# ScalarE as a third issuer of the value pages in a fused decoder step

**Profile.** One profiled execution on the slowest core, in us unless ns is written; L12 is line 12 of the kernel. 1 busy time (PEld: TensorE's weight loads), 2 busy tenths in 40 slices (PEclk: granted clock), 3 DMA queues, 4 the chain that ended last, 5 costly groups with the idle time before them and its releaser, 6 DMA issues.

```text
span 1581.5 us, 36029 instructions
## 1 busy us (share of the span) xinstructions
PE 1529.1 (97%) x14584; PEld 1484.6 (94%) x14584; DVE 944.3 (60%) x1159; ACT 645.4 (41%) x757; POOL 186.9 (12%) x287
## 2 busy tenths in 40 slices
PE   7999999999899889999999999999999999999996
PEld 7999999999798789998899999999999999999995
DVE  4445746567763355774586666666666644445566
ACT  5344343333424354464543433553333333333344
POOL 0000202021777300101000000000001000000000
PEclk9999999999999999999999999999999999999998
DMA  8788889785999975746644555556667655555453
GB/s 285 271 338 327 320 293 346 273 318 220 287 256 269 288 280 182 292 163 246 208 173 170 186 173 172 187 186 207 234 248 265 212 183 174 179 182 186 160 179 115
DMA packets 105635, 365.16 MB, mean 231 GB/s; under 512 B 14529, under 2 KB 48650, under 8 KB 78634
## 3 DMA queue, kind: packets, MB, share of 16 engines
q1 hardware_dynamic: 90834, 322.66, 58.8%
q0 software_dynamic: 12896, 39.73, 7.3%
q10 hardware_dynamic: 1792, 1.20, 0.4%
HBM read 353.27 MB, written 10.47 MB: 230 GB/s over the span
## 4 chain that ended last, share of the span: by engine, by line
PE 78%; DVE 7%; SPq 5%; ACT 4%; DMA 3%; issue 3%; ACTq 0%; DVEq 0%
PE psum_g L518 21%; PE psum_g L519 21%; PE psum_g L520 21%; PE M L2192 3%; PE M L2207 3%; DVE wl L502 2%; ACT wh L497 2%; SPq L612 2%; SPq L644 2%; PE M L518 1%; PE M L519 1%; PE M L520 1%; PE psum_g L2496 1%; SPq L684 1%; DMA raw<-w_in_t 1%
## 5 line engine op out<-in xcount | busy, mean ns | idle before, releaser
L518 PE MATMUL psum_g<-xh,wh 128*128 128x264 f32 (+1 forms) x2382 | 696.4, 292 | 7.3 <-DVE wl L502 3.7
L519 PE MATMUL psum_g<-xl,wh 128*128 128x264 f32 (+1 forms) x2382 | 677.5, 284 | 0.0
L520 PE MATMUL psum_g<-xh,wl 128*128 128x264 f32 (+1 forms) x2382 | 677.0, 284 | 0.0
L502 DVE TENSOR_TENSOR wl<-raw,wh 128x2048 fp32r<-128x2048 f32 (+1 forms) x205 | 462.9, 2258 | 305.1 <-ACT wh L497 304.2
L497 ACT CAST wh<-raw 128x2048 fp32r<-128x2048 f32 (+1 forms) x221 | 414.6, 1876 | 250.8 <-PE psum_g L520 205.0
L518 PEld LDWEIGHTS psum_g<-xh,wh 128*128 128x128 f32 x2382 | 450.5, 189 | 21.9 <-issue 14.9
L519 PEld LDWEIGHTS psum_g<-xl,wh 128*128 128x128 f32 x2382 | 450.8, 189 | 3.1 <-issue 2.9
L520 PEld LDWEIGHTS psum_g<-xh,wl 128*128 128x128 f32 x2382 | 448.8, 188 | 0.0
L518 PE MATMUL psum_g<-gh,wh 128*128 128x264 f32 x704 | 200.4, 285 | 0.3 <-DVE wl L502 0.3
L519 PE MATMUL psum_g<-gl,wh 128*128 128x264 f32 x704 | 199.4, 283 | 0.0
L520 PE MATMUL psum_g<-gh,wl 128*128 128x264 f32 x704 | 199.4, 283 | 0.0
(11 more groups left out here) (444 smaller groups left out, 1790.1 us busy)
## 6 DMA issues: line engine op xcount, KB each, us to landing
raw<-w_t SPq DMA_DIRECT2D x88, 1024.0 KB, 4.8
raw<-w_in_t SPq DMA_DIRECT2D x53, 1024.0 KB, 7.8
kring<-cache_k_t SPq DMA_DIRECT2D x96, 512.0 KB, 5.1
sraw<-cache_k_t SPq DMA_DIRECT2D x32, 512.0 KB, 6.4
raw<-w_out_t SPq DMA_DIRECT2D x16, 1024.0 KB, 4.9
raw<-w2a_t SPq DMA_DIRECT2D x16, 1024.0 KB, 4.8
raw<-w2b_t SPq DMA_DIRECT2D x16, 1024.0 KB, 4.8
raw<-w2c_t SPq DMA_DIRECT2D x16, 768.0 KB, 4.2
```

The costliest lines, as they stand in the source:

```text
L502: eng.tensor_tensor(wl[:, u % 2, 0:nk], raw[:, u % 2, 0:nk], wh[:, u % 2, 0:nk].bitcast(F32), ALU.subtract).then_inc(raw_used, 1)
L518: nc.tensor.matmul(out, hi_w, x_hi(k), start=(k == order[0]), stop=False)
L519: nc.tensor.matmul(out, hi_w, x_lo(k), start=False, stop=False)
L520: last = nc.tensor.matmul(out, lo_w, x_hi(k), start=False, stop=(k == order[-1]))
```

**Old kernel.**

- time, median of 3 runs: 1584.08 us (1583.78 to 1584.59)
- the profiled execution: 1583.34 us, span 1581.5 us
- TensorE busy, share of the span: 97%
- VectorE, ScalarE, GpSimd: 60%, 41%, 12%
- mean DMA rate: 231 GB/s
- value pages issued: from 395 to 531 us
- by SyncE: 192 pages
- by GpSimd: 192 pages

**Reference program.**

```python
def moba_attend(q, kb, vb, kmean, q_pos, rel_bias):
    ...
    gate = jnp.einsum('bqhd,bhnd->bqhn', qf, kmean)
    past = jnp.arange(NB)[None, :] < own[:, None]
    gate = jnp.where(past[None, :, None, :], gate, -jnp.inf)
    top_s, top_i = lax.top_k(gate, K)
    ...
    kg = kb[bi, hi, idx].astype(jnp.float32)
    vg = vb[bi, hi, idx].astype(jnp.float32)
    s = jnp.einsum('bqhd,bqhtkd->bqhtk', qf, kg) * HEAD_DIM ** -0.5
    ...
    p = jax.nn.softmax(s.reshape(B, Q, H, -1), axis=-1).reshape(s.shape)
    return jnp.einsum('bqhtk,bqhtkd->bqhd', p, vg)

def sample_mixer(...):
    ...
    past_k = k_pool[page_table].reshape(B, -1, H_MOBA, HEAD_DIM)
    past_v = v_pool[page_table].reshape(B, -1, H_MOBA, HEAD_DIM)
    ...
    ob = moba_attend(qb, kbl, vbl, kmean, q_pos, rel_bias)
    return merge_groups(oa, ob, w_out_l, x.dtype), kb, vb, S_new, new_conv
```

**Change tried.** ScalarE issues pages 10 to 13 of each group, SyncE pages 0 to 9 and GpSimd pages 14 to 23. The semaphores that tell of a full group go by issuer instead of by page slot. ScalarE issues groups 0 and 1 in unit 33 after its `project`, group 2 in unit 34, and from unit 35 on up to two groups a unit: one between `project` and `exps`, one behind `exps`.

```diff
--- before.py
+++ after.py
@@ -400,7 +400,7 @@
         c_dve = steps("c_dve", ["mx", "rc", "pr", "oo"])
         z_act, z_dve = (steps(f"z_{e}", [name]) for e, name in (("act", "z"), ("dve", "oz")))
         slope_in = [sem(f"slope_in{s}") for s in range(2)]
-        v_full = [sem(f"v_full{s}") for s in range(12)]
+        v_full = {by: [sem(f"v_full_{by}{s}") for s in range(3)] for by in ("sp", "act", "pool")}
         v_used, v_spread = sem("v_used"), sem("v_spread")
         d_state = [sem(f"d_state{s}") for s in range(2)]
         g_pe = steps("g_pe", ["kq", "rows0", "rows1", "turn"])
@@ -597,20 +597,20 @@
             wait(eng, f_dve, "lo1")
             eng.wait_ge(e_out, E_OUT)
 
-        def load_values(eng, kind, group, heads):
+        def load_values(eng, kind, by, group, share):
 
             b, half = divmod(group, 2)
-            at = (b * H + heads[0]) * 6
+            at = (b * H + 4 * half) * 6
             _, pages = nc.values_load_multi_w_load_instructions(
-                pid_row[:, at:at + 6 * len(heads)], engines={kind}, min_val=0, max_val=a["cache_v"].shape[1] - 1,
+                pid_row[:, at + share.start:at + share.stop], engines={kind}, min_val=0, max_val=a["cache_v"].shape[1] - 1,
                 skip_runtime_bounds_check_because="each value is an entry of the page table")
             if group >= 3:
                 eng.wait_ge(v_used, group - 2)
-            for n_, h in enumerate(heads):
-                s = 4 * (group % 3) + h % 4
-                for t in range(6):
-                    eng.dma_start(v_pages[s][:, t], a["cache_v"][0, ds(pages[6 * n_ + t], 1), :, h].rearrange("a t d -> t (a d)"))\
-                       .then_inc(v_full[s], 16)
+            for n_, page in zip(share, pages):
+                h, t = divmod(n_, 6)
+                s = 4 * (group % 3) + h
+                eng.dma_start(v_pages[s][:, t], a["cache_v"][0, ds(page, 1), :, 4 * half + h].rearrange("a t d -> t (a d)"))\
+                   .then_inc(v_full[by][group % 3], 16)
 
 
         @block.sync
@@ -675,8 +675,7 @@
                 load_unit(sp, turn, u, mixer_tile(u) if u < UNITS else w_tile(a["w_out_t"], u - UNITS))
 
             def values(group):
-                half = group % 2
-                load_values(sp, mybir.EngineType.SP, group, (4 * half, 4 * half + 1))
+                load_values(sp, mybir.EngineType.SP, "sp", group, range(0, 10))
 
             def load_states(first, last):
                 for b in range(first, last):
@@ -802,8 +801,8 @@
                 wait(pool, b_dve, "sf", p)
                 pool.dma_start(o["dn_prompt"][0, 0, 2 * p:2 * p + 2].rearrange("h d e -> d h e"), sf).then_inc(s_out, 16)
 
-            def values(group, heads=(2, 3)):
-                load_values(pool, mybir.EngineType.Pool, group, tuple(4 * (group % 2) + h for h in heads))
+            def values(group, share=range(14, 24)):
+                load_values(pool, mybir.EngineType.Pool, "pool", group, share)
 
             for p in range(3):
                 decays(p)
@@ -821,9 +820,9 @@
             decays(3)
             values(1)
             wait(pool, e_dve, f"c{BLOCKS - 1}")
-            values(2, (2,))
+            values(2, range(14, 18))
             wait(pool, e_pe, "pown")
-            values(2, (3,))
+            values(2, range(18, 24))
             for group in range(3, 16):
                 values(group)
             store_state(3)
@@ -1047,6 +1046,9 @@
 
             def load_slope(j):
                 act.dma_start(slope[:, j % 2], bass.AP(gr_scratch.tensor, j * OHW, [[1, P], [1, SEQ]])).then_inc(slope_in[j % 2], 16)
+
+            def values(group):
+                load_values(act, mybir.EngineType.Activation, "act", group, range(10, 14))
 
             for u in range(UNITS):
                 upper(act, turn, u + 1)
@@ -1119,11 +1121,20 @@
                     convolved(i)
                 elif 0 <= i < n and u % 4 == 1:
                     norms(i)
+                if u == KEY_UNITS + 1:
+                    act.wait_ge(pid_back, 16)
+                    values(0)
+                    values(1)
                 if u == KEY_UNITS + 2:
                     wait(act, e_dve, "max")
                     nc.scalar.activation(probs, probs, ACT.Exp, bias=pstat[:, 0:1], accum_out=pstat[:, 1:2]).then_inc(e_act.sem, 1)
+                    values(2)
+                if 1 <= j and 2 * j + 2 < 16:
+                    values(2 * j + 2)
                 if 0 <= j < H:
                     exps(j)
+                    if 2 * j + 3 < 16:
+                        values(2 * j + 3)
                     if j + 2 < H:
                         load_slope(j + 2)
 
@@ -2312,8 +2323,8 @@
                 pe.wait_ge(v_spread, b + 1)
                 if group == 0:
                     wait(pe, e_dve, "pown")
-                for g in range(4):
-                    pe.wait_ge(v_full[4 * (group % 3) + g], 96 * (group // 3 + 1))
+                for by, count in (("sp", 160), ("act", 64), ("pool", 160)):
+                    pe.wait_ge(v_full[by][group % 3], count * (group // 3 + 1))
                 for t in range(6):
                     for g in range(4):
                         last = nc.tensor.matmul(M[32 * g:32 * g + 8, 0, half * P:(half + 1) * P],
```

**Outcome.** New time over old: 1.0219, so slower.

The change made the kernel slower: 1619.94 us (median of 4 runs, 1616.02 to 1622.44) against 1584.34 us for the kernel before; the ratio is 1.0219, 95% interval 1.0196 to 1.0242. The profiled execution took 1616.02 us.

A forecast was written before the change was run, and what follows sets the result against it. TensorE was taken as bound by its own work until about 500 us, with SyncE behind that. Stalls 20 + 5 for units 40 and 41 - 9 regained = 16 us slower, 1599 us; range 1579 to 1617 us.

The forecast's parts named there:

- the slower products behind the new stalls: TensorE's products after its waits in units 35 to 41; the forecast sum had no term for them.
- the first groups of ScalarE, in units 33 and 34: ScalarE's first three page groups, taken as hidden behind the picking of the blocks, at no cost.
- The price of an issue: On ScalarE at SyncE's prices: 0.75 + 4 x 0.53 = 2.9 us a group of four pages, 5.8 us a unit.
- The path: One group delays the exponentials by some 0.5 us; the second precedes the weight rounding and the copy, slack 0.6 us.
- The stalls: TensorE waits about 2.8 us in each of seven units, 20 us; units 40 and 41 cost some 5 us more.
- the clock: Granted clock of 0.68 from 530 to 540 us, worth about 3 us; no clock cost added for new stalls.
- the idle stretch that was to go: TensorE idle for 2.9 us from 530 to 540 us, on weights and states that SyncE issues late.
- The gain at the end: About 9 us back from TensorE's idle times and low clock between 530 and 560 us.
- the relief of SyncE: Two pages a group fewer on SyncE, about 1.1 us, so that it keeps up with TensorE.
- GpSimd would save as much as SyncE: Two pages a group fewer on GpSimd were to save it about 1.1 us, like SyncE.
- the other side that the forecast named: ScalarE's sequencer issues ahead, copies stay in time, only the 9 us come back: 1575 us; faster was given 0.2.

**Why the prediction had the direction and missed the size.**

The main cause: ScalarE issued its pages right ahead of three pieces of work that TensorE waits for (the exponentials, the rounding of the next weights, and the copy of the turned probabilities). The kernel took 1619.94 us against 1584.34 us before; with the same pages issued by ScalarE in its idle places it took 1584.26 us, as fast as before (ratio 0.9999, 0.9989 to 1.0008). With ScalarE issuing 512-byte transfers in place of pages, and the pages all left to SyncE and GpSimd, it took 1634.42 us. So it is issue time at the wrong place, not traffic. The forecast was 1599 us, 1579 to 1617 us: slower, as measured, but 16 us for a loss of 36 us, and the measured time lies above the range. Two terms that it put at nothing failed: the slower products behind the new stalls, most of it their lower clock, 12.6 us, and the first groups of ScalarE, in units 33 and 34, 6.5 us. (A unit is counted here from the moment at which ScalarE takes up its sum to the next such moment.)

- The price of an issue was right. A group was put at 2.9 us; four pages took 1.9 to 3.1 us, with a fetch of 0.92 us ahead of them that partly ran beside other work.
- The path was right: exponentials and copy, behind one group each. With only the group behind the exponentials moved away, TensorE's wait for the copy fell from 17.5 to 0.3 us and the kernel took 1594.01 us; its wait for the exponentials stayed, 11.3 against 11.7 us.
- The stalls came out right in total, in part by luck. The forecast had 2.8 us in each of seven units and 5 us more in two of them, 25 us; between the take-ups of units 35 and 42 TensorE's idle time grew by 25.1 us, from 5.4 to 30.5 us. But the five units that were forecast at 2.8 us grew by 3.7 us on average, and the two at 5.3 us by 3.4 us. The first of the seven issues one group and not two. The forecast let the copy come 3.4 us later (two groups, 5.8 us, less a wait of 2.4 us ahead of the exponentials), of which a slack of 0.6 us was to be hidden. The copy came 3.5 to 6.0 us later behind its unit's sum than before: the exponentials started 0.3 to 3.2 us later, not some 0.5 us, and the slope load behind the groups (0.45 to 1.26 us) moved onto the path with them. The waits for exponentials and copy grew by 26.9 us in all, from 2.3 to 29.2 us. TensorE's waits in these units, before, then after (L2300 and L2311 are the same product, for the exponentials; L2316 is for the copy; columns: total us, times, longest):

```profile
PE M L2300 <- DVE kring L1628: 2.3, 4, 1.1
```

```profile
PE M L2316 <- ACT kring L1045: 17.5, 7, 3.7
...
PE M L2311 <- DVE kring L1639: 11.7, 7, 4.0
```

- The step that failed most was the clock. It was put at nothing for these stalls, though the forecast had priced it for the idle stretch that was to go. Between the take-ups of units 35 and 42 TensorE ran 1301 products in both kernels. It was busy with them for 100.0 us at a granted clock of 1.00 before, and for 112.6 us at 0.90 after, 12.6 us more. In the two units whose clock stayed at 1.00 busy time grew by 0.5 us each, in the other five, at 0.76 to 0.92, by 1.7 to 3.6 us each: most of the 12.6 us goes with the clock, some of it doesn't. Behind one of the stalls, from 498 to 501 us, the granted clock was 0.50, the lower of the two levels (1.2 GHz), and products ran 0.22 us apart in place of 0.12 us. With the idle time this makes up the whole growth of the stretch, 25.1 + 12.6 = 37.7 us. The two stretches, before and after (columns: busy by engine with TensorE first, then clock, DMA share, GB/s):

```profile
420.11:525.47 105.36, 100.00 (x1301) 92.71 (x1303) 53.79 (x107) 37.07 (x73) 81.98 (x154) 1.00 0.92 261
```

```profile
428.21:571.29 143.08, 112.63 (x1301) 101.83 (x1303) 55.05 (x108) 37.93 (x72) 72.49 (x135) 0.90 0.78 224
```

- The first groups were taken as hidden behind the picking of the blocks, and weren't. Two groups of ScalarE in unit 33 stand ahead of a weight rounding, and TensorE waited 7.9 us for the weights in one piece, where it had waited 2.3 us (before, then after):

```profile
PE psum_g L518 <- DVE wl L502: 2.3, 1, 2.3
```

```profile
PE psum_g L518 <- DVE wl L502: 7.9, 1, 7.9
```

The stretch from unit 33 to 35 grew by 6.5 us. With those two groups moved to the wait for the largest score it took 22.9 us in place of 27.9 us in the profiled execution; the kernel as a whole, 1617.79 us (1608.97 to 1619.98), was not faster beyond its spread than the 1619.94 us of the change.

- The gain at the end was about right in size, but it doesn't need the source that was named, the relief of SyncE. Units 42 to 45 took 27.7 us in place of 39.2 us, 11.5 us less against 9 us forecast. But with all pages left to SyncE and GpSimd, and ScalarE slowed in place, that stretch took 27.7 us too: a TensorE that runs late is no longer waiting for SyncE.
- That GpSimd would save as much as SyncE, about 1.1 us a group, was wrong. Its two pages fewer saved 1.2 us a group, while its fetch of ten page numbers, from number 14 on, took 2.27 us in the median where twelve from number 12 on had taken 0.81 us. That hid the relief when ScalarE's issues were out of the way: 1584.26 us. With twelve numbers fetched again, by GpSimd and by SyncE (whose fetch had gone from 0.75 to 0.95 us), the kernel took 1573.52 us against 1583.52 us for the kernel before (0.9943, 0.9921 to 0.9965). So the relief is worth some 10 us, close to the other side that the forecast named, 1575 us.

The Trainium skill, in "DMA: Bandwidth & Descriptors", section "Issuing engines are not separate DMA queues", states that DMAs of all issuing engines run on the same 16 engines and that more issuers save only the sequencer's time of starting them. The traces agree as far as they go: with three issuers no faster landing shows, 4.2 us from issue to landing of a page in the median against 3.8 us before, and 64 transfers of 512 bytes from ScalarE cost more than its 64 pages of 64 KB, 1634.42 against 1619.94 us.

The sum by measured terms, 25.1 for the stalls + 12.6 for the slower products + 6.5 for the first groups - 11.5 for the gain at the end = 32.7 us, is close to the growth of the span, 32.8 us; the forecast had 25, nothing, nothing and 9 us.

**What to carry to other kernels.**

In this kernel an engine that computes could issue DMA for nothing, but only where its next work isn't on the path: find in its timeline where it waits for the engine that sets the pace, and put the issue there, not behind the last instruction that happens to be ready. Price a delay by the whole chain up to the pacing engine, and add the clock that a stall costs it. When work is divided anew, look again at the small fetches that feed it: here one of them ate the relief.

**What was not expected of the hardware.**

- The time of a register fetch changed with the numbers it read. GpSimd: 12 numbers from number 12 of a group on 0.81 us, 10 from number 14 on 2.27 us. SyncE: 12 from the start of a group 0.75 us, 10 from there 0.95 us. ScalarE: 4 from number 10 on 0.92 us. GpSimd's third group came in two parts: 6 numbers from number 12 on took 0.81 us and 6 from number 18 on 1.40 us in the kernel before, and 4 from number 14 on took 0.95 us in the kernel with ScalarE's issues moved. So neither the count nor the place gives the time alone; what rule they follow stays open.
- A DMA of 512 bytes into DRAM held ScalarE's sequencer longer (511 ns) than a page of 64 KB into the on-chip memory (355 ns).
